# Two-layer backbone with top-2 mixture of experts: expert loop pipelined over blocks, with four weight slots and two token buffers

**Trace summary.** The page is one execution under the profiler, slowest core; times in us unless marked ns, Lnnn a source line. Parts: engine busy times, 40 slices in busy tenths (PEclk is TensorE's granted clock), DMA queues, the critical chain, the costliest instruction groups (busy, mean ns, idle before and its releaser), DMA issues.

```text
span 2524.3 us, 37702 instructions
## 1 busy us (share of the span) xinstructions
PE 2219.6 (88%) x12824; PEld 1799.4 (71%) x12824; DVE 1583.7 (63%) x2276; ACT 1351.3 (54%) x1947; POOL 821.5 (33%) x636
## 2 busy tenths in 40 slices
PE   3899998879499999999964999987959999999994
PEld 2888996744377777777743889966447777777773
DVE  2433324643588888888868424255358888888885
ACT  2222225541188888888853222254128888888883
POOL 2210004440144444444425200044014444444441
PEclk7999999999599999999986999988959999999997
DMA  7355343120589999999942562432169999999983
GB/s 284 116 192 202 109 117 94 53 76 26 212 323 362 359 343 354 352 348 357 354 158 99 176 213 76 134 86 86 58 254 341 337 351 351 341 346 345 345 323 123
DMA packets 120522, 579.10 MB, mean 229 GB/s; under 512 B 23664, under 2 KB 25456, under 8 KB 97904
## 3 DMA queue, kind: packets, MB, share of 16 engines
q1 hardware_dynamic: 100848, 556.82, 60.5%
q0 software_dynamic: 19584, 21.03, 2.4%
HBM read 575.67 MB, written 50.86 MB: 248 GB/s over the span
## 4 chain that ended last, share of the span: by engine, by line
PE 74%; DVE 8%; issue 7%; ACT 5%; DMA 3%; POOL 2%; SPq 1%; POOLq 1%; DVEq 0%; ACTq 0%
PE PS L1212 36%; PE PS L970 20%; PE PS L1141 6%; ACT w_hi L1536 3%; PE PS L1239 2%; PE PS L906 2%; PE PS L1016 1%; PE PS L1193 1%; PE PS L1033 1%; PE PS L1001 1%; DVE arena L2101 1%; DVE arena L1740 1%; PE PS L1135 1%; DMA arena<-in_ada_w 1%; POOLq L352 1%
## 5 line engine op out<-in xcount | busy, mean ns | idle before, releaser
L2071 DVE TENSOR_TENSOR w_lo<-arena,w_hi 128x1024 fp32r<-128x1024 f32 x640 | 827.4, 1326 | 132.8 <-ACT w_hi L1536 111.2
L1536 ACT ACTIVATE w_hi<-arena 128x1024 fp32r<-128x1024 f32 x768 | 800.7, 1062 | 118.7 <-PE PS L1212 111.1
L970 PE MATMUL PS<-wc_hi,h_hi 128*128 128x256 f32 x1408 | 412.3, 293 | 26.4 <-DVE h_lo L1748 21.3
L877 POOL TENSOR_TENSOR w_lo<-arena,w_hi 128x1024 fp32r<-128x1024 f32 x128 | 351.2, 2744 | 201.9 <-ACT w_hi L1536 201.9
L970 PE MATMUL PS<-wc_hi,h_lo 128*128 128x256 f32 x1408 | 403.7, 287 | 0.0
L970 PE MATMUL PS<-wc_lo,h_hi 128*128 128x256 f32 x1408 | 403.5, 287 | 0.0
L1212 PE MATMUL PS<-w_lo,x_hi 128*128 128x512 f32 x1024 | 324.1, 398 | 5.6
L1212 PE MATMUL PS<-w_hi,x_hi 128*128 128x512 f32 x1024 | 317.3, 391 | 4.3 <-ACT w_hi L1536 4.3
L970 PEld LDWEIGHTS PS<-wc_hi,h_hi 128*128 128x128 f32 x1408 | 275.3, 196 | 61.3 <-issue 61.3
L1212 PE MATMUL PS<-w_hi,x_lo 128*128 128x512 f32 x1024 | 316.9, 391 | 0.0
L970 PEld LDWEIGHTS PS<-wc_hi,h_lo 128*128 128x128 f32 x1408 | 275.9, 196 | 0.0
(11 more groups left out here) (214 smaller groups left out, 3024.2 us busy)
## 6 DMA issues: line engine op xcount, KB each, us to landing
arena<-in_exp_w_gate SPq DMA_DIRECT2D x64, 2048.0 KB, 9.6
arena<-in_exp_w_up SPq DMA_DIRECT2D x64, 2048.0 KB, 8.9
arena<-in_exp_w_down SPq DMA_DIRECT2D x64, 2048.0 KB, 8.6
arena<-in_w_in SPq DMA_DIRECT2D x64, 512.0 KB, 4.0
arena<-in_ada_w SPq DMA_DIRECT2D x20, 1024.0 KB, 4.9
bc<-in_ada_w SPq DMA_DIRECT2D x20, 1024.0 KB, 4.8
arena<-y_d SPq DMA_DIRECT2D x20, 512.0 KB, 8.5
arena<-in_ada_w SPq DMA_DIRECT2D x4, 2048.0 KB, 14.4
```

The lines of the kernel that those rows point to most:

```text
L877: pool.tensor_tensor(w_lo[u % 3][:, :, :], raw(s, u), w_hi[u % 3][:, :, :].bitcast(F32), ALU.subtract).then_inc(S(l, "wlo_pool"), 1)
L970: mm = pe.matmul(bank[:, tile * HC:(tile + 1) * HC], x[:, kk, t * P:(t + 1) * P], y[w % 3][:, k, :], start=(kk == 0 and i == 0 and tile == 0),
L1536: act_e.activation(w_hi[u % 3][:, :, :], raw(s, u), ACT.Copy).then_inc(S(l, "whi_ready"), 1)
L2071: dve.tensor_tensor(dst, src, hi.bitcast(F32), ALU.subtract).then_inc(S(l, ready), 1)
```

**Timings so far.**

| what | value |
|---|---|
| device time, median of 3 runs | 2522.66 us (2522.63 to 2525.5) |
| the profiled execution's own time | 2526.11 us |
| span of the profile | 2524.3 us, mean granted clock 0.938 |
| busy share of the span | TensorE 88%, VectorE 63%, ScalarE 54%, GpSimd 33% |
| chain that ended last, by engine | TensorE 74%, VectorE 8%, issue 7%, ScalarE 5%, DMA 3% |
| chain that ended last, by line | the experts' matmuls (L1212) 36%, the input projection (L970) 20% |
| `w_lo` on VectorE (L2071) | 640 instructions, mean 1326 ns |
| `w_lo` on GpSimd (L877) | 128 instructions, mean 2744 ns |
| `w_hi` on ScalarE (L1536) | 768 instructions, mean 1062 ns |
| DMA while the first blocks' weights load (660 to 678 us) | 389 to 465 GB/s |

**Computes.**

```python
# cut from _moe: tokens sorted by expert, padded to blocks of MOE_BLOCK = 128 rows
def run(args):
    tok_b, e_b = args
    xb = h_pad[tok_b]                                   # 128 x 1024
    return (jax.nn.silu(xb @ w_gate[e_b]) * (xb @ w_up[e_b])) @ w_down[e_b]   # 1024x512, 1024x512, 512x1024
y = lax.map(run, (buf_tok.reshape(nb, MOE_BLOCK), blk_exp)).reshape(P, D)
out = jnp.zeros((T + 1, D), h.dtype).at[buf_tok].add(y * buf_w[:, None].astype(y.dtype))
```

**Modification.** TensorE works through a block's units in the order 2 to 7 of this block, 0 and 1 of the next, 8 to 11 of this block; units 0 and 1 of the first block stand ahead of the loop. The next block's tokens are transposed after unit 3, and the activations between the next block's units 0 and 1. The weights' high and low parts get a fourth slot and the tokens' parts a second buffer, both in a tile (`bcs`) that held the modulation rows; the loads of the next layer's rows into that tile now wait for the last unit. The other engines follow the same order of units. The last two blocks are unrolled behind the loop, since the very last one has no next block.

```diff
 POOL_LOWS = [7, 9]
 DVE_LOWS = [u for u in range(UNITS) if u not in POOL_LOWS]
+N_W = 4
+AHEAD = 2
+BODY = [(2, 0), (3, 0), (4, 0), (5, 0), (6, 0), (7, 0), (0, 1), (1, 1), (8, 0), (9, 0), (10, 0), (11, 0)]
+LAST_BODY = [(u, 0) for u in range(AHEAD, UNITS)]
+X_AT = 2
...
-        x_hi = split("x_hi", arena_at + 4 * 112 * K, [KD, P])
-        x_lo = split("x_lo", arena_at + 4 * 116 * K, [KD, P])
+        x_hi = [split("x_hi0", arena_at + 4 * 112 * K, [KD, P]), split("x_hi1", bcs_at, [KD, P])]
+        x_lo = [split("x_lo0", arena_at + 4 * 116 * K, [KD, P]), split("x_lo1", bcs_at + 4 * D, [KD, P])]
         a_hi = split("a_hi", arena_at + 4 * 120 * K, [4, P])
         a_lo = split("a_lo", arena_at + 4 * 122 * K, [4, P])
-        w_hi = [split(f"w_hi{i}", hT_at + 4 * i * D, [2, FF]) for i in range(3)]
-        w_lo = [split(f"w_lo{i}", hT_at + 4 * (3 + i) * D, [2, FF]) for i in range(3)]
+        w_hi = [split(f"w_hi{i}", at, [2, FF])
+                for i, at in enumerate([hT_at + 4 * i * D for i in range(3)] + [bcs_at + 8 * D])]
+        w_lo = [split(f"w_lo{i}", at, [2, FF])
+                for i, at in enumerate([hT_at + 4 * (3 + i) * D for i in range(3)] + [bcs_at + 12 * D])]
 
         y_at = [QA + i * D for i in range(9)] + [104 * K, 116 * K, 120 * K]
...
             return lat + ([(d, i, True) for d in range(2) for i in range(2)] if with_ctx(l) else [])
+
+        def body(last):
+
+            return LAST_BODY if last else BODY
+
+        def position(b, j):
+
+            return AHEAD + UNITS * b + j
+
+        def dve_lows(b, j, last):
+
+            return AHEAD + len(DVE_LOWS) * b + sum(u in DVE_LOWS for u, _ in body(last)[:j + 1])
+
...
                         b = 2 * i + s
-                        for first, last, load in ((0, 4, expert_gate), (4, 8, expert_up), (8, 12, expert_down)):
-                            sp.wait_ge(S(l, "wlo_ready"), b * len(DVE_LOWS) + sum(u < last for u in DVE_LOWS))
-                            if any(first <= u < last for u in POOL_LOWS):
+                        for first, load in ((0, expert_gate), (4, expert_up), (8, expert_down)):
+                            j = BODY.index((first + 3, 0))
+                            sp.wait_ge(S(l, "wlo_ready"), dve_lows(b, j, False))
+                            if any(first <= u < first + 4 for u in POOL_LOWS):
                                 sp.sem_inc(passed, 1)
...
 
+                    sp.sem_inc(passed, 1)
+                    sp.wait_ge(S(l, "w_used"), 2 * n_pairs * UNITS + N_W)
                     for n, (i, q) in enumerate(((0, 1), (0, 0), (1, 1), (1, 0))):
...
 
                 store(slice(0, 1), 1, 1)
                 pool.sem_inc(S(l, "yb_free"), 1)
-                with pool.Fori(0, n_pairs) as i:
+                def pool_body(i, s, last):
+                    b = 2 * i + s
+                    pool.wait_ge(S(l, f"xg_used{s}"), i + 1)
+                    gather(s, bass.ds(b + 2, 1), i + 2)
+                    store_last(b, s)
+                    for j, (u, _) in enumerate(body(last)):
+                        if u in POOL_LOWS:
+                            pool.wait_ge(S(l, "whi_ready"), position(b, j) + 1)
+                            w = (AHEAD + j) % N_W
+                            pool.tensor_tensor(w_lo[w][:, :, :], raw(s, u), w_hi[w][:, :, :].bitcast(F32),
+                                               ALU.subtract).then_inc(S(l, "wlo_pool"), 1)
+
+                with pool.Fori(0, last_pair) as i:
                     for s in range(2):
-                        b = 2 * i + s
-                        pool.wait_ge(S(l, f"xg_used{s}"), i + 1)
-                        gather(s, bass.ds(b + 2, 1), i + 2)
-                        store_last(b, s)
-                        for u in POOL_LOWS:
-                            pool.wait_ge(S(l, "whi_ready"), b * UNITS + u + 1)
-                            pool.tensor_tensor(w_lo[u % 3][:, :, :], raw(s, u), w_hi[u % 3][:, :, :].bitcast(F32),
-                                               ALU.subtract).then_inc(S(l, "wlo_pool"), 1)
-                store_last(2 * n_pairs, 0)
-                pool.wait_ge(S(l, "y_out"), 32 * n_pairs + 32)
+                        pool_body(i, s, False)
                 for s in range(2):
-                    pool.wait_ge(S(l, f"xg_in{s}"), 16 * n_pairs + 16)
+                    pool_body(last_pair, s, s == 1)
+                store_last(2 * last_pair + 2, 0)
+                pool.wait_ge(S(l, "y_out"), 32 * last_pair + 64)
+                for s in range(2):
+                    pool.wait_ge(S(l, f"xg_in{s}"), 16 * last_pair + 32)
                 pool.sem_inc(passed, 1)
...
-                def unit(b, u, hi, lo, banks, start, stop):
-
-                    pe.wait_ge(S(l, "whi_ready"), b * UNITS + u + 1)
-                    products = [(hi, w_hi), (lo, w_hi), (hi, w_lo)]
-                    if u >= 8:
-
+                def unit(place, low, u, w, x, b):
+
+                    pe.wait_ge(S(l, "whi_ready"), place + 1)
+                    if u < 8:
+                        k = 2 * (u % 4)
+                        banks = [PS[2 + u // 4]] * 2
+                        hi, lo = ([v[x][:, k + q, :] for q in range(2)] for v in (x_hi, x_lo))
+                        products = [(hi, w_hi), (lo, w_hi), (hi, w_lo)]
+                    else:
+                        banks = [PS[5], PS[6]]
+                        hi, lo = ([v[:, u - 8, :]] * 2 for v in (a_hi, a_lo))
                         products = [(hi, w_hi), (hi, w_lo), (lo, w_hi)]
-                    for i, (x, w) in enumerate(products):
-                        if w is w_lo and u in POOL_LOWS:
-                            pe.wait_ge(S(l, "wlo_pool"), b * len(POOL_LOWS) + POOL_LOWS.index(u) + 1)
-                        elif w is w_lo:
-                            pe.wait_ge(S(l, "wlo_ready"), b * len(DVE_LOWS) + DVE_LOWS.index(u) + 1)
+                    for i, (v, ws) in enumerate(products):
+                        if ws is w_lo:
+                            pe.wait_ge(S(l, "wlo_pool" if u in POOL_LOWS else "wlo_ready"), low)
                         if u in (8, 10) and i == 2:
                             pe.wait_ge(S(l, "alo_ready"), 2 * b + (u - 6) // 2)
                         for k in range(2):
                             one = banks[0] is banks[1]
-                            mm = pe.matmul(banks[k][:, :], x[k], w[u % 3][:, k, :],
-                                           start=start and i == 0 and (k == 0 or not one),
-                                           stop=stop and i == 2 and (k == 1 or not one))
+                            mm = pe.matmul(banks[k][:, :], v[k], ws[w][:, k, :],
+                                           start=u % 4 == 0 and i == 0 and (k == 0 or not one),
+                                           stop=u % 4 == 3 and i == 2 and (k == 1 or not one))
                     mm.then_inc(S(l, "w_used"), 1)
+
+                def pe_body(i, s, last):
+                    o = 1 - s
+                    b = 2 * i + s
+                    for j, (u, ahead) in enumerate(body(last)):
+                        if j == X_AT and not last:
+                            pe.wait_ge(S(l, f"xg_in{o}"), 16 * i + 16 + 16 * s)
+                            turn_x(o, 0).then_inc(S(l, "xt_done"), 1)
+                            turn_x(o, 1).then_inc(S(l, f"xg_used{o}"), 1)
+                        if (u, ahead) == (0, 1):
+
+                            pe.wait_ge(S(l, "gate_step"), b + 1)
+                            pe.wait_ge(S(l, "xhi_ready"), 2 * b + 4)
+                            pe.wait_ge(S(l, "xlo_ready"), 2 * b + 4)
+                        if (j == ACT_T_AT and not last) or (u == 8 and last):
+                            for half in range(2):
+                                pe.wait_ge(S(l, "a_ready"), 2 * b + half + 1)
+                                for f in range(2 * half, 2 * half + 2):
+                                    mm = pe.transpose(PS[4 + 3 * half][:, f % 2 * P:(f % 2 + 1) * P],
+                                                      act[:, f * P:(f + 1) * P], ident[:, :])
+                                mm.then_inc(S(l, "at_done"), 1)
+                        if u == 8:
+                            pe.wait_ge(S(l, "y_copied"), 2 * b + 2)
+                        if u in (8, 10):
+                            pe.wait_ge(S(l, "ahi_ready"), 2 * b + (u - 6) // 2)
+                        count = (pool_lows if u in POOL_LOWS else dve_lows)(b, j, last)
+                        unit(position(b, j), count, u, (AHEAD + j) % N_W, s ^ ahead, b)
 
                 pe.wait_ge(S(l, "xg_in0"), 16)
                 turn_x(0, 0).then_inc(S(l, "xt_done"), 1)
                 turn_x(0, 1).then_inc(S(l, "xg_used0"), 1)
-                n_pairs = pe.value_load(ints[0:1, 79:80], min_val=NE // 2, max_val=NBLK // 2 - 1)
-                with pe.Fori(0, n_pairs) as i:
+                last_pair = pe.value_load(ints[0:1, 78:79], min_val=NE // 2 - 1, max_val=NBLK // 2 - 2)
```

(254 more changed lines are left out.)

**Effect.** Slower: a run takes 0.93% more time than it did.

The kernel with the change takes 2545.56 us (median of 4 runs, 2543.61 to 2546.98), the one before 2522.64 us in the same comparison (4 runs). The ratio is 1.0093, with a 95% interval of 1.008 to 1.0106: slower by 0.9%, where a gain of 62 us was forecast.

What follows compares the result with a forecast made beforehand. TensorE was taken to bound the expert loops; 1.23 us over 64 blocks make 79 us, less 4, 5 and 8 us leaves 62 us: 2523 - 62 = 2461 us, range 2443 to 2496 us.

Steps and rivals of the forecast that it cites:

- TensorE bounds the expert loop: Expert loops: TensorE's chain repeats every 18.92 us at full granted clock, and no other engine is as busy in a block.
- three short waits: TensorE, once per block: 0.51 us for unit 7's low part, 0.43 us for multiplied activations, 0.29 us for unit 9's; 1.23 us.
- The third: TensorE's wait in each block for the low part of unit 9, 0.29 us.
- the change takes them away: Fourth slot starts low parts 1.37 us earlier, covering 0.51 and 0.29 us; next block's unit 0 covers 0.43 us.
- still fits into a block of 17.7 us: Expert block: VectorE with 16.2 us and ScalarE with 15.3 us still fit into about 17.7 us, with less slack.
- 8 us would be lost to waits coming up elsewhere: Whole run: 8 us taken off the gain for waits that come up elsewhere once TensorE is faster.
- DMA would follow: Expert loops: DMA must move 373 GB/s; first loads ran at over 389, so it follows, perhaps not wholly.
- The rival: DMA gives no more than 349 GB/s, block stays 18.9 us, some 8 us added: 2531 us; slower was given 0.05.
- the later loads of the modulation rows cost 5 us: After the loop: the next layer's modulation rows, now loaded only there, take 5 us off the gain.
- The last blocks: First and last block of each loop gain less: 4 us taken off; unrolled blocks were counted only in the 2531 us case.

**Why the prediction was wrong.**

The main cause of the measured slowdown: in each steady block VectorE's low part of weight unit 8 starts 0.17 us after GpSimd has begun its low part of unit 9, is held until that ends, takes 3.3 us in place of 1.2, and makes TensorE's weight load wait 1.39 us. (A low part is the raw weights less their rounded part.) With one added wait that lets VectorE go first at this place, and all work as in the change, the kernel takes 2478 us instead of 2546; with all low parts on VectorE it takes 2458 us.

Point by point:

- **That TensorE bounds the expert loop and loses about 1.2 us per block to three short waits.** The bound was right, the size was near. With GpSimd's unit 9 cut to 64 of 1024 columns (the rest left out) and no wait for a low part left, the block takes 17.83 us, of which 72 matmuls at 0.228 us are 16.4 us and twelve transposes 1.4 us. So 1.09 us of 18.92 could be had; the forecast took the sum of the weight loads' waits, 1.23 us, though a weight load partly overlaps the matmul ahead of it.
- **Which waits they are.** Two were named rightly, unit 7's low part from GpSimd and the multiplied activations. The third, 0.29 us for a low part of VectorE, was put down to unit 9; in the trace of before it stands at 902.9 us, in the third of the four down units that begin at 899.5 us, so it is unit 10's (GpSimd makes unit 9's).
- **That the change takes them away.** Right for the waits for low parts, and nearly so for the activations (0.43 to 0.20 us). But the fourth slot alone, in the old order, took the block from 18.92 to 18.43 us only, and left the wait of 0.29 us for VectorE's low part in place, which the forecast had the slot cover; that wait went only once the new order came in too.
- **That VectorE, busy 16.2 us, still fits into a block of 17.7 us with less slack.** This is the step that failed. The forecast treated VectorE's busy time as a fixed load. In fact 1.0 us of it was already time held by GpSimd (the low part of unit 8 took 2.25 us before, and 1.2 us alone), and how much is held depends on which instructions of the two engines overlap, and which starts first. The new order raised the held time to 1.0 us at the two low parts beside GpSimd's unit 7 and 2.1 us at unit 8, and VectorE's busy time from 16.2 to 18.0 us per block with the same 18 instructions. (Neighbouring instructions overlap by up to 0.1 us, so busy time and held time don't grow alike.) The hint was in the trace of before: one low part in ten took 2.25 us, and GpSimd's took 2.4 or 3.1 us. That slow one stood right ahead of the multiplication for which TensorE waited 0.43 us, so this wait too had probably come from a hold of 1.0 us; no run tested that.
- **That 8 us would be lost to waits coming up elsewhere.** The right kind of term, at a tenth of its size. The block took 19.10 us where it takes 17.83 without the new wait; 1.27 us times 62 steady blocks is 79 us, and it ate the whole gain.
- **That DMA would follow.** Right. The rival, that the DMA engines give no more than 349 GB/s, fell: in blocks of 17.8 us, once the hold was out of the way, they moved 369 to 374 GB/s and no instruction waited for a weight load.
- **That the later loads of the modulation rows cost 5 us.** Near: the stretch between the two loops grew by 4.4 us. On the chain that ended last, the last block's rows of results went out in 3.16 us before and in 9.37 us after, when the four later loads were in flight (9.2 us with the fourth slot alone, which loads these rows just as late).
- **The last blocks.** They were expected to gain less. The two loops lost 7.9 and 9.1 us, of which 31 steady blocks at 0.18 us make 5.6; the other 2.3 and 3.5 us fall mainly to the last block of each, where GpSimd's two low parts came back to back, VectorE's unit 8 took 5.57 us across both, TensorE stood still for 3.0 us, and its granted clock was 0.50 for 6.4 us at the end of the second loop and for some 3.2 us at the end of the first.

Why VectorE comes second is the new order itself. Before, it came to unit 8's low part 1.4 us ahead of GpSimd's start on unit 9, so that there GpSimd was the one held (3.08 us in place of 2.40), which cost TensorE nothing; then, beside GpSimd's unit 9, it did the multiplication and the low parts of the activations, which read one input from PSUM and kept their lengths (0.74 and 0.76 us). The change puts the tokens' low parts and the multiplication ahead of unit 8. The loss also needed both meetings: with GpSimd's unit 7 cut to 64 of 1024 columns (the rest left out), VectorE was through its two low parts in 2.36 in place of 3.43 us, won the race at unit 8 by 0.47 us, and the kernel took 2453 us; with unit 9 cut instead it took 2461 us. And it needed the meeting to be where TensorE waits: with VectorE sent first at unit 8, the next of its low parts was held instead (2.69 us in place of 1.2), and the block was still 1.0 us shorter. A gap of 0.17 us in arrival decides over 1.39 us of waiting per block.

The Trainium skill has this rule on the page "SBUF — State Buffer", section "Who interferes with whom": a VectorE instruction with two SBUF inputs contends with a GpSimd instruction that reads SBUF, the port pair that they share is an exclusive lock, and the order of issue decides who blocks, while a VectorE instruction with at most one SBUF input, outside the 2-port modes, doesn't contend. The traces agree in both directions: VectorE's low part of unit 8 ended 1.08 us after GpSimd's, and GpSimd's copy of 128 indices took 1.19 us, until VectorE's low part had ended, where it took 0.18 us in the kernel before; the PSUM-fed instructions were not stretched.

**What to carry to other kernels.**

If VectorE and GpSimd share a stage, read each instruction's duration by its neighbours, not as a mean: an instruction of one shape with two lengths (here 1.2 and 2.25 us) can be a meeting of the two engines, and a new order can move it onto the critical path at a greater length. When an order is changed, write the two engines' instructions beside each other and put GpSimd's under VectorE's PSUM-fed ones (no run here tried that), or settle with a semaphore who goes first, so that the hold falls where TensorE doesn't wait. Also price the plain alternative: here VectorE had less to carry with all twelve low parts to itself (17.0 us busy in a block of 17.8) than with ten and GpSimd's help (18.0 in 19.1).

**What the runs showed of the hardware.**

The price of a meeting depends on who comes first: GpSimd starting 0.17 us first costs VectorE 2.1 us, VectorE starting 0.47 us first costs GpSimd 0.6 us. The difference goes with that in length, 2.4 against 1.2 us for the same 128x1024 subtraction: the one that comes second waits for what is left of the other, some 2.2 us in the first case and 0.75 us in the second. And in an otherwise full loop TensorE's granted clock fell to 0.50 around an idle stretch of 3.0 us, in the last of it in one loop and 2.1 us behind its end in the other, and came back after 6.4 and some 3.2 us; the idle 0.95 us in each steady block left it at 1.00.
